# Every fourth relu copy of the index logits made by VectorE

**Trace summary.** How to read it: one execution, slowest core, us unless ns; L and a number is a source line. 1 busy time by engine, 2 the same in 40 slices (tenths; PEclk the granted TensorE clock), 3 DMA queues, 4 the chain that set the end, 5 groups by cost and what they waited for, 6 DMA issues and landing times.

```text
span 2280.0 us, 52449 instructions; the slowest of 8 cores (2267.5 to 2280.0 us)
## 1 busy us (share of the span) xinstructions
PE 1997.8 (88%) x17692; PEld 1255.7 (55%) x17692; DVE 1208.4 (53%) x2401; ACT 1247.7 (55%) x2708; POOL 217.4 (10%) x217
## 2 busy tenths in 40 slices
PE   0068979899999989989999999999999999889999
PEld 0046445546465564746565565676676577654444
DVE  5665022354555646566574648466667545555443
ACT  0136127587777766676776765668656555542000
POOL 0010211000001000000101000110110111230000
PEclk9979989999999999999999999999999999989999
DMA  9983422211202122121212111333333221575554
GB/s 285 338 262 123 121 69 71 48 43 25 50 25 68 27 46 48 23 52 26 65 30 45 43 43 46 96 91 106 108 109 93 73 56 42 152 204 155 159 150 143
DMA packets 255409, 214.10 MB, mean 94 GB/s; under 512 B 27441, under 2 KB 220337, under 8 KB 253105
## 3 DMA queue, kind: packets, MB, share of 16 engines
q1 hardware_dynamic: 241330, 189.77, 31.0%
q10 hardware_dynamic: 13824, 20.98, 2.5%
HBM read 185.55 MB, written 25.17 MB: 92 GB/s over the span
## 4 chain that ended last, share of the span: by engine, by line
PE 73%; ACT 9%; issue 6%; DMA 5%; DVE 4%; SPq 2%; ACTq 0%; POOL 0%; DVEq 0%; POOLq 0%
PE ps L1176 18%; PE ps L1180 17%; PE ps L1156 10%; PE ps L1236 5%; PE ps L1195 5%; PE ps L1099 5%; PE ps L1247 4%; PE ps L1226 4%; ACT P L727 4%; DMA hT<-w_ada 2%; PE ps L1204 2%; DMA stg<-w_in 1%; ACT M L764 1%; DVE P L992 1%; ACT sd L754 1%
## 5 line engine op out<-in xcount | busy, mean ns | idle before, releaser
L727 ACT ACTIVATE P<-ps,small 128x128 bf16<-128x128 f32 (+2 forms) x1088 | 453.2, 479 | 274.7 <-PE ps L1195 145.8
L1176 PE MATMUL ps<-W,hT 128*128 128x128 bf16 x8192 | 497.4, 220 | 0.0
L1180 PE MATMUL ps<-hT,W 128*128 128x512 bf16 x2048 | 489.3, 385 | 0.1
L1176 PEld LDWEIGHTS ps<-W,hT 128*128 128x128 bf16 x8192 | 473.0, 98 | 19.7 <-issue 3.2
L764 ACT ACTIVATE M<-ps 128x512 bf16<-128x512 f32 (+3 forms) x640 | 319.8, 537 | 153.6 <-PE ps L1236 126.8
L586 POOL CAST W<-stg 128x1024 bf16<-128x1024 f32 (+1 forms) x150 | 171.1, 1166 | 1635.1 <-PE ps L1176 755.6
L1180 PEld LDWEIGHTS ps<-hT,W 128*128 128x128 bf16 x2048 | 196.9, 99 | 221.0 <-issue 16.1
L1024 DVE TENSOR_SCALAR_CACHE_REDUCE M<-RI,small 128x384 uint8<-128x384 f32 (+7 forms) x196 | 282.3, 1472 | 0.2
L992 DVE TENSOR_TENSOR P<-P,mask 128x512 bf16<-128x512 bf16 (+1 forms) x320 | 206.1, 662 | 122.8 <-ACT P L727 120.1
L1226 PE MATMUL ps<-RP,P 128*128 128x129 bf16 x2176 | 227.9, 220 | 46.9 <-DVE P L992 30.8
L1236 PE MATMUL ps<-RI 128*128 128x512 bf16 (+3 forms) x640 | 216.0, 350 | 39.7 <-ACT bmT L803 18.2
(11 more groups left out here) (126 smaller groups left out, 1957.0 us busy)
## 6 DMA issues: line engine op xcount, KB each, us to landing
stg<-w_in SPq DMA_DIRECT2D x144, 512.0 KB, 5.7
hT<-w_ada SPq DMA_DIRECT2D x32, 1024.0 KB, 22.5
M<-w_ada SPq DMA_DIRECT2D x64, 256.0 KB, 3.0
bmT<-x SPq DMA_DIRECT2D x42, 256.0 KB, 4.4
RI<-x SPq DMA_DIRECT2D x10, 1024.0 KB, 18.0
stg<-w_out SPq DMA_DIRECT2D x16, 512.0 KB, 6.5
M<-w_out SPq DMA_DIRECT2D x16, 512.0 KB, 7.6
M<-x SPq DMA_DIRECT2D x22, 256.0 KB, 4.3
```

Of the source, the lines that this page charges most:

```text
L727: ins = e.activation(out=Pt[k % 4][:, lo:hi], in_=PS[n % 3][:, lo:hi], func=AF.Exp, bias=biasc[:, bcol:bcol + 1], scale=1.0)
L1176: ins = e.matmul(out=bank[:, b * 128:(b + 1) * 128], lhsT=hT[:, dh, tb * 128:(tb + 1) * 128], rhs=W[r][:, dh, :], start=(dh == 0), stop=(d ...
L1180: ins = e.matmul(out=bank, lhsT=W[r][:, dh, :], rhs=hT[:, dh, i * 512:(i + 1) * 512], start=(dh == 0), stop=(dh == 15))
```

**Old kernel.**

- time, median of 3 runs: 2299.65 us (2296.97 to 2300.12)
- span of the profiled execution (slowest of 8 cores): 2280.0 us
- spans of the 8 cores: 2267.5 to 2280.0 us
- TensorE (PE) busy: 1997.8 us, 88%
- ScalarE (ACT) busy: 1247.7 us, 55%
- VectorE (DVE) busy: 1208.4 us, 53%
- mean granted TensorE clock, core 0: 0.978
- chain that ended last: PE 73%, ACT 9%, issue 6%, DMA 5%, DVE 4%

**Task.**

```python
logits = einsum('bqhd,bsd->bqhs', q_idx, k_idx) * IDX_DIM ** -0.5      # 16 heads of 64
score  = einsum('bqh,bqhs->bqs', w_idx, relu(logits)) * IDX_HEADS ** -0.5
score  = where(key_pos <= q_pos, score, -1e30)
_, sel = top_k(score, 256)            # keys of the DSA group's attention
# DSA: softmax attention over sel; MoBA: attention over the own block and the top 3 past blocks
out = x + gate * (concat(ya * silu(za), yb * silu(zb)) @ w_out)
```

**Patch.** VectorE makes the relu copy of index heads 3, 7, 11 and 15 of each chunk (160 of 640 copies), at the place that the step has in the common order; ScalarE skips those. A semaphore `v_ring` of VectorE stands in for `a_ring` of ScalarE on those ring slots: for TensorE's next use of the bank and for its step A.

```diff
+BY_VECTOR = {_n for _s, _n in RING.items() if _s[1] == "L" and _s[4] % 4 == 3}
...
+        v_ring = Sem("v_ring")
...
# ScalarE, step L
                         n, nl = RING[p, "L", tb, ch, h], LOGIT[tb, ch, h]
+                        if n in BY_VECTOR:
+                            continue
...
# VectorE, between the steps Z and F
+                    elif s[0] == "L" and RING[(p,) + s] in BY_VECTOR:
+                        tb, ch, h = s[1:]
+                        n, nl = RING[p, "L", tb, ch, h], LOGIT[tb, ch, h]
+                        cw = min(512, 128 * (tb + 1) - 512 * ch)
+                        e.wait_ge(*t_ring.at(n))
+                        if nl >= 3:
+                            e.wait_ge(*t_acc.at(nl - 3))
+                        e.tensor_scalar(out=rts[nl % 3][:, 0:cw], in0=PS[n % 3][:, 0:cw], scalar1=0.0, scalar2=None, op0=ALU.max).then_inc(*v_ring.up(n))
...
# TensorE, ring(): slot n-3 must be free
-                    e.wait_ge(*a_ring.at(n - 3))
+                    e.wait_ge(*(v_ring if n - 3 in BY_VECTOR else a_ring).at(n - 3))
...
# TensorE, step A
-                        e.wait_ge(*a_ring.at(RING[p, "L", tb, ch, h]))
+                        n = RING[p, "L", tb, ch, h]
+                        e.wait_ge(*(v_ring if n in BY_VECTOR else a_ring).at(n))
```

More of the change, by code:

```diff
@@ L410, in build_nc @@
         sems = [d_const, d_c, *d_ada, *d_x, *d_w, *d_qs, *d_qi, *d_ys, *d_yr, *d_gada, d_gb, *d_wo[0], *d_wo[1], *d_xo, *d_out,
-                t_mod, t_x, t_proj, t_ring, t_acc, t_pv, t_out, a_mod, a_x, a_proj, a_sq, a_ring, a_rs, a_score,
+                t_mod, t_x, t_proj, t_ring, t_acc, t_pv, t_out, a_mod, a_x, a_proj, a_sq, a_ring, v_ring, a_rs, a_score,
                 v_mod, v_ada, v_x, v_norm, v_proj, v_dg, v_top, v_mask, v_gate, v_pm, v_y, v_out, v_gated, p_const, p_cast, p_top, p_wo]
```

**Effect.** Run time went up by 3.2%.

| | before | after |
|---|---|---|
| time, median of 5 | 2299.65 us | 2375.05 us |
| ratio | | 1.0323, 95% interval 1.0259 to 1.0387 |
| span of the profiled execution | 2280.0 us | 2351.4 us |
| its own time | | 2352.93 us |
| first relu copy to last block-mask copy, core 0 | 331.3 to 1357.9 us | 332.3 to 1432.6 us |

In some executions of any of the kernels one die (cores 0 to 3, or cores 4 to 7) ran longer at a lower granted clock; the ratios leave these out, and beside them stand die medians, the median time of a die's four cores over the dies that were not held back so: 2274 us before (2270 to 2278) and 2347 us after (2345 to 2351).

A forecast was written before the change was run, and what follows sets the result against it. The prediction took TensorE to bound the stretch of the index scores. From 2300 us it added 50 us of stalls for late VectorE copies and took off 15 us for ScalarE's relief: 2335 us, range 2285 to 2390.

The forecast's parts named there:

- TensorE bounds the stretch.: While the index scores are made, 331 to 1354 us, TensorE sets the pace: busy 185.2 of 200 us.
- ScalarE's relief is worth 15 us.: In the index scores, ScalarE losing 160 copies shortens only its queues behind a norm or exponential: 15 us gained.
- VectorE's 160 copies cost 110 us of its own time and fit into its idle time.: In the index scores, 160 copies at about 0.69 us, 110 us, nearly fit VectorE's idle 82 in 200 us.
- the 94 us for ScalarE's loss: In the index scores, ScalarE loses 160 copies of 0.59 us each, 94 us of work.
- Four in ten of the 140 copies beside a bisection come late, by 0.9 us past the slack: 50 us.: VectorE blocks ahead of relu copies delay them beyond some 2 us that TensorE can spare: 50 us of stalls.
- The lower clock: TensorE's granted clock during the index scores: the sum 2300 + 50 - 15 has no term for it.
- VectorE finishes its rounds early, copies are seldom late, 20 us come back.: In the index scores, two engines drain banks in bursts, giving 2280 us; faster by over 0.2% had chance 0.20.
- The rival that norms and gates delay the copies: VectorE waits for ScalarE before norms and gates; moving them behind copies gives ratio 1.015 or less; no chance given.

**Why the prediction was wrong in size, with the direction and the mechanism right.**

**The main cause.** TensorE lost 70 us waiting for VectorE's relu copies, which came late because VectorE, working in order, was inside a long block of bisection work when the logit was ready. With the bisection's scans and ranges cut to 128 scores, and the copies left where the change put them, those waits fell to 24 us and the kernel took 1.0035 times the time before (0.9989 to 1.0081) instead of 1.032. With 44 of the 98 rounds that stand among copies moved behind the next copy, and no engine's work changed, 23 us of the waits and about 20 us of the time came back. The other 50 us or so have no experiment that keeps every engine's work as it is; the trace of the changed kernel shows what VectorE was doing ahead of each late copy: 36 us of the waits stood behind a round, 17 us behind a range, 9 us behind the key sum (a reduction of 2.28 us), the rest behind norms, gates and other short work.

The Trainium skill says in PSUM — Partial Sum Buffer, section "Engine vs sequencer instructions", that the queues of ScalarE, VectorE and GpSimd are strictly first in, first out. The trace agrees: ahead of the longest wait the logit was made at 951.76 us and TensorE had nothing left to do from 955.0 us on, and the copy still began only at 958.75 us, when the key sum, the gate product and the round ahead of it had ended.

**"TensorE bounds the stretch."** Right: the stretch of the index scores grew by 74 us, while VectorE was busy 636 of its 1100 us and ScalarE 660.

**"ScalarE's relief is worth 15 us."** Right in size: with the copies made by nobody and waited for by nobody the kernel was 13 us faster than before (ratio 0.9944, 0.9923 to 0.9966), which is the most that it can be worth, and in the changed kernel TensorE waited 20 us less for ScalarE's releases (95.7 against 115.6 us). Taking 60 us of work from ScalarE brought so little because 104 of the 116 us for which TensorE waited on its releases stayed when the copies were gone.

**"VectorE's 160 copies cost 110 us of its own time and fit into its idle time."** Right, a little high: 97 us. The 110 us took the widest copy's time for all of them, as did the 94 us for ScalarE's loss, of which its busy time shows 60.

**"Four in ten of the 140 copies beside a bisection come late, by 0.9 us past the slack: 50 us."** This term of the sum was mis-sized: it measured 70 us. The number of waits, 53, is close to the 56 of the estimate, but that is luck. Only 30 of them, at 1.8 us each, stood behind a round or a range: 53 us, near the 50 by two errors that cancel. The estimate set one round of 3.3 us against a slack of 2 us for all of them; a range, which scans both query blocks twice and holds VectorE for 5 to 7 us, cost 17 us in six waits. The term also had nothing for the rest, 18 us behind the key sum, norms, gates and other steps. The longest wait, 4.6 us, had three blocks in a row ahead of the copy: the key sum, a gate product and a round. And a round comes up less often than the prediction says, 14 in the 128 us of a phase, one in 9 us, against a copy every 6 to 7.

**What the sum left out.** The lower clock, a term that the prediction put at nothing without a reason. Around the end of many long waits there are a few microseconds in which matmuls run at half speed: on core 0, 13 of the 19 waits for a copy of 2 us or more had such a fall of the clock within 2.2 us of their end. The median core spent 63 us of the stretch at a granted clock of 0.5, where it had spent 21 us before. At half speed 42 us more are worth up to 21 us, an estimate. Added up: 2300 + 70 (waits for copies) + 21 (clock) - 20 (ScalarE's releases) = 2371 us, against 2375 measured. The last term and the clock are read from the traces and not tested by an experiment of their own, and the terms overlap where TensorE stands still at the lower clock, so that the sum comes so close is partly luck.

The Trainium skill names a loss of this kind in TensorE: Matmul & The Clock Gate, section "A second HAM failure mode: psum-queue depth-cycling": pauses between groups of matmuls that cycle through PSUM banks let the clock go back and forth. The trace agrees: a matmul of 512 columns took 0.58 us behind the longest wait, and 0.38 us ahead of it.

**"VectorE finishes its rounds early, copies are seldom late, 20 us come back."** This, the strongest way to the other side, did not happen: 53 copies came late. With the copies in its order VectorE stood idle for 170 us ahead of them, mostly for the logit; that this kept it from running ahead with its rounds is argued, not tested.

**The rival that norms and gates delay the copies** because VectorE stands at them until ScalarE is done: with 41 of them moved behind the next copy the kernel took 1.0333 times the time before (1.0269 to 1.0397), no better. They are not the main cause.

**What stays open.** Moving rounds alone left some 50 us of loss, and moving ranges too made TensorE wait 25 us for norm products that it had not waited for before. Whether copies on VectorE could be made free by splitting the ranges and the key sum was not tried. Nor can the runs say how much of the cure by short scans is due to shorter blocks, and how much to VectorE having a third less to do.

**What to carry to other kernels.**

Before a release that TensorE needs soon is given to a second engine, compare the longest piece of work in that engine's order with the time TensorE can do without the bank, not its idle share: here 42% idle time did not help against pieces of 2 to 7 us ahead of a ring of three banks. Moving such a piece only helps if no other release stands behind it, so look at all that the engine frees. And price waits of 2 us or more on TensorE with the slower clock that came with 13 of 19 of them here.

**What the runs showed of the hardware that was not expected.**

VectorE's relu from PSUM was nearly as fast as ScalarE's: 682 ns against 591 ns for most copies, and 277 against 259 ns for the narrowest. The time at the lower clock did not follow the waits in proportion: with the rounds moved and a third of the waits for copies gone it stayed at 61 us on the median core, against 63; with short scans it was 36 us, without copies 17, and in the kernel before 21.
